# Mixer 0's input, gate, query and key projections by one level of Strassen's scheme, with the value projection first

### What does this kernel compute?

```python
def mixer_ab(h, w_in, conv_w, conv_b, w_a, b_a, w_x, b_x, lam, rel_bias, w_out):
    z = h @ w_in                                   # 512 x 1024 @ 1024 x 2560
    xa, ga, q, k, v = jnp.split(z, [512, 1024, 1536, 2048], axis=-1)
    ya = rg_lru(causal_depthwise_conv(xa, conv_w, conv_b), w_a, b_a, w_x, b_x, lam) * jax.nn.gelu(ga)
    yb = chunked_rel_attention(q.reshape(hs), k.reshape(hs), v.reshape(hs), rel_bias)
    return jnp.concatenate([ya, yb], axis=-1) @ w_out
# then a mixture of 32 experts (layer 0), another mixer and 32 experts (layer 1)
```

### Which lines change?

Each of the four projections becomes two units of 256 output channels. A unit's weights (1024 x 256) and `xT` (1024 x 512) are seen as 2 x 2 blocks, and the unit's 2 x 2 blocks of output come from seven products of blocks (4 matmuls of 256 columns each) in place of eight. GpSimd makes the five sums of weight blocks of a unit, VectorE the five sums of `xT` blocks once, in part in place after the values are done. Products go to three banks: X (two products, side by side), Y (two, and later two more added into the same bank, "Y2"), Z (one). ScalarE keeps X in SBUF; VectorE joins X, Y, Z and Y2 into the four blocks of output. The value projection stays as it was but comes first, its weights in four loads. The small gate products are put between units 3 and 5, GpSimd's copy of `x` comes ahead of its masks, and the output weights are loaded when the last units leave their slots.

```diff
+UNITS = 8
+UNIT_OF = {"xa": 0, "ga": 2, "q": 4, "k": 6}
+W_SLOT, V_SLOT = (0, 1, 2, 0, 1, 2, 0, 1), 2
...
+        def w_raw(u):
+            return ring[:, W_SLOT[u], 0:2048].rearrange("p (c n) -> p c n", c=NC)
+        def w_new(u, i):
+            return ring[:, W_SLOT[u], 2048 + 512 * i:2560 + 512 * i].rearrange("p (c n) -> p c n", c=KH)
+        def w_form(u, form):
+            raw = w_raw(u)
+            return {"11": raw[:, 0:KH, 0:P], "22": raw[:, KH:NC, P:2 * P], "5": raw[:, KH:NC, 0:P],
+                    "2": raw[:, 0:KH, P:2 * P], "1": w_new(u, 0), "6": w_new(u, 1), "7": w_new(u, 2)}[form]
+        def kept_sums(u):
+            return ring[:, W_SLOT[u], 3584:4096].rearrange("p (b t) -> p b t", b=2)
         m0 = carve(slots(6, 2), [("q", (4, T)), ("k", (4, T)), ("strip", (4, T)), ("wa", (4, P)),
...
+                  "3": xT[:, 0:KH, H2:T], "4": xT[:, KH:NC, 0:H2]}
         m1 = carve(slots(6, 2), [("q", (2, T)), ("kk", (2, T)), ("b", (2, T)), ("v", (2, T)), ("sg", (2, T)),
                                  ("e", (2, T)), ("qk", (2, T)), ("attn", (2, T))])
...
         for m in range(4):
-            bk.add(("ra", m), 4 + m % 2)
-            bk.add(("ix", m), 6 + m % 2)
-        for name, first in (("k", 0), ("v", 4)):
-            for m in range(4):
-                bk.add((name, m), first + m)
+            bk.add(("v", m), 4 + m)
+        for u in range(UNITS):
+            for k, job in enumerate(("X", "Y", "Z")):
+                bk.add((job, u), 3 * (u % 2) + k)
+            bk.add(("Y2", u), 3 * (u % 2) + 1)
+        for m in range(4):
+            bk.add(("ra", m), 6)
+            bk.add(("ix", m), 7)
         for n in range(NA + 2):
             for z in range(2):
...
+            for i in range(4):
+                sp.dma_start(wblock(V_SLOT, NC)[:, 2 * i:2 * i + 2, :],
+                             ab_w_in[0][256 * i:256 * i + 256, 2048:2560].rearrange("(c p) n -> p c n", p=P)
+                             ).then_inc(v_in[i], 16)
+            unit_load(0)
+            unit_load(1)
             sp.wait_ge(diag_zero, 2)
...
-            last_of = [("xa", 3), ("ga", 3), ("q", 3), ("k", 3), ("v", 3)]
-            for i in range(3, 7):
-                wait_full(sp, last_of[i - 3])
-                w0_load(i)
+            for m in range(4):
+                wait_full(sp, ("v", m))
+            unit_load(2)
+            for u in range(3, UNITS):
+                wait_full(sp, ("Z", u - 3))
+                unit_load(u)
+            for nb in range(2):
+                wait_drained(sp, ("Y2", UNITS - 3 + nb))
+                out_load(nb)
...
+            def project_values():
+                for i in range(4):
+                    pe.wait_ge(v_in[i], 16)
+                    for m in range(4):
+                        job = ("v", m)
+                        if i == 0:
+                            opens(job)
+                        for c in (2 * i, 2 * i + 1):
+                            mm = nc.tensor.matmul(bank(job)[:], xT[:, c, m * P:(m + 1) * P], wblock(V_SLOT, NC)[:, c, :],
+                                                  start=(c == 0), stop=(c == NC - 1))
+                        if i == 3:
+                            fills(mm, job)
+            def product(dst, u, w, b, start, stop, late=False):
+                for c in range(KH):
+                    mm = nc.tensor.matmul(dst, w_form(u, w)[:, c, :], x_form[b][:, c, :], start=(start and c == 0),
+                                          stop=(stop and c == KH - 1), skip_group_check=late)
+                return mm
+            def unit_main(u, first=True, rest=True):
+                if first:
+                    s, k = w0_in[u]
+                    pe.wait_ge(ring_in[s], 16 * k)
+                    X = opens(("X", u))
+                    pe.wait_ge(forms_ready, 5 * u + 2)
+                    product(X[:, 0:H2], u, "5", "22", True, False)
+                    pe.wait_ge(forms_ready, 5 * u + 4)
+                    fills(product(X[:, H2:T], u, "2", "11", False, True), ("X", u))
+                if rest:
+                    if u == 0:
+                        pe.wait_ge(x_formed, 5)
+                    Y = opens(("Y", u))
+                    product(Y[:, 0:H2], u, "11", "3", True, False)
+                    fills(product(Y[:, H2:T], u, "22", "4", False, True), ("Y", u))
+                    Z = opens(("Z", u))
+                    pe.wait_ge(forms_ready, 5 * u + 5)
+                    fills(product(Z[:, 0:H2], u, "1", "1", True, True), ("Z", u))
+            def unit_late(u):
+                Y = opens(("Y2", u))
+                product(Y[:, 0:H2], u, "6", "6", False, False, True)
+                fills(product(Y[:, H2:T], u, "7", "7", False, True, True), ("Y2", u))
+            def gates(m):
+                if m == 0:
+                    pe.wait_ge(diag_in, 64)
+                pe.wait_ge(xc_ready, m + 1)
+                for name, w in (("ra", m0["wa"]), ("ix", m0["wx"])):
+                    dst = opens((name, m))
+                    fills(nc.tensor.matmul(dst[:], w[:, m, :], m0["xc"][:, m, :], start=True, stop=True), (name, m))
...
-            proj0(2, "q")
-            pe.wait_ge(diag_in, 64)
-            for m in range(4):
-                pe.wait_ge(xc_ready, m + 1)
-                for name, w in (("ra", m0["wa"]), ("ix", m0["wx"])):
-                    dst = opens((name, m))
-                    fills(nc.tensor.matmul(dst[:], w[:, m, :], m0["xc"][:, m, :], start=True, stop=True), (name, m))
-            proj0(3, "k")
-            proj0(4, "v")
+            project_values()
+            unit_main(0)
+            for u in range(1, 4):
+                unit_main(u)
+                unit_late(u - 1)
+            gates(0)
+            unit_main(4, rest=False)
+            gates(1)
+            unit_main(4, first=False)
+            gates(2)
+            unit_late(3)
+            gates(3)
+            for u in range(5, UNITS):
+                unit_main(u)
+                unit_late(u - 1)
+            unit_late(UNITS - 1)
             scores(0)
             early = {0: [(0, 0), (0, 1)], 1: [(1, 0), (1, 1)], 2: [(2, 0)], 3: [(2, 1)], 4: [(3, 0)], 5: [(3, 1)],
...
+            def keep_sums(u):
+                job = ("X", u)
+                wait_full(act, job)
+                drains(A(kept_sums(u), bank(job)[:].rearrange("p (b t) -> p b t", b=2), ACT.Copy,
+                         scale=0.125 if u // 2 * 2 == UNIT_OF["q"] else 1.0), job)
+            def gate_values(m):
                 for name, dst, b in (("ra", "r", "b_a"), ("ix", "i", "b_x")):
                     wait_full(act, (name, m))
                     drains(A(m0[dst][:, m, :], bank((name, m))[:], ACT.Sigmoid, bias=at[b][:, m:m + 1]), (name, m))
-            act.wait_ge(h_made, NT)
+            for u in range(4):
+                keep_sums(u)
+            gate_values(0)
+            keep_sums(4)
+            for m in range(1, 4):
+                gate_values(m)
             act.wait_ge(cl_ready, 2)
             for m in range(4):
                 wait_drained(act, ("ra", m))
                 A(m0["a"][:, m, :], m0["r"][:, m, :], ACT.Exp, scale=cl[:, 0, m:m + 1]).then_inc(rg_a, 1)
             act.wait_ge(rg_a, 4)
+            keep_sums(5)
             for m in range(4):
                 A(m0["r"][:, m, :], m0["r"][:, m, :], ACT.Tanh, scale=cl[:, 1, m:m + 1]).then_inc(rg_t, 1)
             act.wait_ge(gelu_in, 1)
             A(m0["xa"][:, :, 0:T], m0["xa"][:, :, 0:T], ACT.Tanh, scale=GELU_B).then_inc(gelu_t, 1)
-            for m in range(4):
-                wait_full(act, ("k", m))
-                drains(A(m0["k"][:, m, :], bank(("k", m))[:], ACT.Copy), ("k", m))
+            keep_sums(6)
             act.wait_ge(rg_m2, 1)
             A(m0["xc"], m0["xc"], ACT.Sqrt).then_inc(rg_m, 1)
-            for m in range(4):
-                wait_full(act, ("v", m))
-                drains(A(m0["v"][:, m, :], bank(("v", m))[:], ACT.Copy), ("v", m))
+            keep_sums(7)
...
+            def unit_forms(u):
+                slot, n = w0_in[u]
+                pool.wait_ge(ring_in[slot], 16 * n)
+                if u >= 3:
+                    wait_full(pool, ("Y2", u - 3))
+                f = lambda form: w_form(u, form)
+                g.tensor_tensor(f("7"), f("5"), f("22"), ALU.add).then_inc(forms_ready, 1)
+                pool.wait_ge(forms_ready, 5 * u + 1)
+                g.tensor_tensor(f("5"), f("5"), f("11"), ALU.add).then_inc(forms_ready, 1)
+                g.tensor_tensor(f("6"), f("2"), f("11"), ALU.add).then_inc(forms_ready, 1)
+                pool.wait_ge(forms_ready, 5 * u + 3)
+                g.tensor_tensor(f("2"), f("2"), f("22"), ALU.add).then_inc(forms_ready, 1)
+                g.tensor_tensor(f("1"), f("11"), f("22"), ALU.subtract).then_inc(forms_ready, 1)
+            unit_forms(0)
+            unit_forms(1)
...
+            for u in range(2, UNITS):
+                unit_forms(u)
...
+            dve.wait_ge(vec_in, 16)
```

(148 more changed lines are left out.)

13 lines of the change are left out of this document (1 added, 12 removed).

### What did one profiled run look like?

One profiled execution on the slowest core, in us unless ns is written; L12 is line 12 of the kernel. 1 busy time (PEld: TensorE's weight loads), 2 busy tenths in 40 slices (PEclk: granted clock), 3 DMA queues, 4 the chain that ended last, 5 costly groups with the idle time before them and its releaser, 6 DMA issues.

```text
span 1591.2 us, 26973 instructions
## 1 busy us (share of the span) xinstructions
PE 1540.1 (97%) x11592; PEld 793.3 (50%) x11592; DVE 553.2 (35%) x1277; ACT 346.0 (22%) x577; POOL 211.1 (13%) x256
## 2 busy tenths in 40 slices
PE   7999999999999999898999999999999999999987
PEld 4444555544444444443566666646544444444442
DVE  4222635322222222225244444445322222222225
ACT  3131621010000000003444555432010000000003
POOL 5000000000000000000244444420010000000000
PEclk9999999999999999999999999999999999999999
DMA  8621056999999999997421112115999999999996
GB/s 301 248 75 53 27 224 260 401 413 427 427 426 426 427 427 426 427 420 308 182 84 54 54 60 94 61 45 233 359 408 428 427 426 426 427 426 427 426 421 257
DMA packets 59403, 472.22 MB, mean 297 GB/s; under 512 B 12929, under 2 KB 12937, under 8 KB 31376
## 3 DMA queue, kind: packets, MB, share of 16 engines
q1 hardware_dynamic: 54336, 462.51, 70.5%
q0 software_dynamic: 4800, 7.87, 1.3%
q10 hardware_dynamic: 144, 0.05, 0.0%
HBM read 452.03 MB, written 24.27 MB: 299 GB/s over the span
## 4 chain that ended last, share of the span: by engine, by line
PE 49%; DMA 3%; DVE 1%; issue 1%; ACT 1%; POOLq 0%; SPq 0%; DVEq 0%; ACTq 0%
PE ps L828 13%; PE ps L663 11%; PE ps L1069 11%; PE ps L843 6%; PE ps L628 3%; DMA sb_ring<-in_w_up_dram 2%; PE ps L1087 2%; DMA sb_ring<-expert_rows 1%; PE ps L834 1%; PE ps L993 0%; PE ps L1128 0%; DVE sb_h L2033 0%; PE ps L1004 0%; ACT sb_work L1203 0%; PE ps L1096 0%
## 5 line engine op out<-in xcount | busy, mean ns | idle before, releaser
L828 PE MATMUL ps<-sb_ring,sb_work 128*56 128x512 f32 x2048 | 453.2, 595 | 18.3 <-issue 15.2
L828 PEld LDWEIGHTS ps<-sb_ring,sb_work 128*56 128x56 f32 x2048 | 147.6, 130 | 310.6 <-issue 310.3
L843 PE MATMUL ps<-sb_ring,sb_work 128*56 128x512 f32 x1024 | 230.9, 593 | 0.6 <-DMA sb_ring<-in_w_down_dram 0.6
L663 PE MATMUL ps<-sb_work,sb_h 128*64 128x112 f32 x4096 | 223.8, 263 | 0.0
L663 PEld LDWEIGHTS ps<-sb_work,sb_h 128*64 128x64 f32 x4096 | 206.1, 139 | 34.3 <-issue 30.8
L1491 POOL DMA_INDIRECT expert_rows<-sb_work,sb_ri x60 | 54.9, 915 | 1118.3 <-DVE sb_work L1883 720.5
L1874 DVE TENSOR_TENSOR sb_work<-sb_work,ps 56x512 f32<-56x512 f32 x64 | 70.0, 1093 | 322.3 <-ACT sb_work L1306 322.2
L1069 PE MATMUL ps<-sb_work,sb_ring 128*128 128x512 f32 x384 | 172.3, 603 | 2.0 <-ACT sb_work L1203 2.0
L1306 ACT ACTIVATE sb_work<-ps 56x512 f32<-56x512 f32 x64 | 37.7, 589 | 437.4 <-PE ps L828 437.4
L843 PEld LDWEIGHTS ps<-sb_ring,sb_work 128*56 128x56 f32 x1024 | 67.2, 130 | 113.4 <-issue 112.3
L1321 ACT ACTIVATE sb_work<-ps 56x512 f32<-56x512 f32 x60 | 35.5, 591 | 393.1 <-PE ps L843 355.4
(11 more groups left out here) (240 smaller groups left out, 1214.3 us busy)
## 6 DMA issues: line engine op xcount, KB each, us to landing
sb_ring<-in_w_down_dram SPq DMA_DIRECT2D x62, 2048.0 KB, 25.4
sb_ring<-in_w_gate_dram SPq DMA_DIRECT2D x54, 2048.0 KB, 21.9
sb_ring<-in_w_up_dram SPq DMA_DIRECT2D x54, 2048.0 KB, 26.4
sb_ring<-in_w_gate_dram SPq DMA_DIRECT2D x18, 1024.0 KB, 25.4
sb_ring<-in_w_up_dram SPq DMA_DIRECT2D x18, 1024.0 KB, 27.8
sb_ring<-in_c_w_in_dram SPq DMA_DIRECT2D x8, 2048.0 KB, 12.0
sb_ring<-in_ab_w_in_dram SPq DMA_DIRECT2D x5, 2048.0 KB, 15.1
expert_rows<-sb_work SPq DMA_DIRECT2D x2, 4096.0 KB, 20.4
```

Source lines behind the costliest of these rows:

```text
L663: mm = nc.tensor.matmul(dst[64 * z:64 * z + 64], a[:, 64 * z:64 * z + 64], b, start=start, stop=stop)
L828: mm = nc.tensor.matmul(dst[64 * z:64 * z + CAP, :], me["xgT"][:, j, c, q * CAP:(q + 1) * CAP], wblock(slots[z], NC)[:, c, :], start=(c == ...
L843: mm = nc.tensor.matmul(dst[64 * z:64 * z + CAP, :], src[:, c * CAP:(c + 1) * CAP], wblock(slots[2], FC)[:, c, z * 512:(z + 1) * 512], sta ...
```

### How fast was the old version?

| | |
|---|---|
| three runs | 1588.66, 1589.89, 1593.15 us |
| profiled execution | span 1591.2 us from first to last instruction; no time of its own is recorded beside it |
| TensorE clock granted, mean | 0.995 of full speed |
| TensorE busy | 1540.1 us (97%) |
| VectorE, ScalarE, GpSimd busy | 553.2, 346.0, 211.1 us |
| first projection matmul, first score matmul | 14.86 us, 159.23 us |
| DMA | 472.22 MB, 297 GB/s over the span |

### What was expected?

TensorE was taken to set the time until the attention: 13.8 us saved on records plus 1.88 us at the start made 15.7 us, of which VectorE's chain left 10, giving 1580.0 us, between 1574 and 1589.

### Faster or slower?

The kernel needs nearly the same time, 0.35% more.

The changed kernel takes 1595.89 us (median of four runs, 1593.62 to 1598.73) against 1589.62 us before: 6.3 us more. The ratio is 1.0035, with a 95% interval of 1.0018 to 1.0052. The profiled execution itself took 1593.74 us, with a span of 1592.0 us. The span of the profiled execution before was 1591.2 us. It happens to hold two stretches of half TensorE clock in the experts that the one after lacks (the windows of 5 us from 1110 and from 1545 us were granted 0.70 and 0.66 of the full clock), which cost it about 3.2 us by that estimate. So the stages are compared by their own times, not by the two spans.

A forecast was written before the change was run, and what follows sets the result against it.

The forecast's parts named there:

- The weight load hides behind 256 columns, so a record takes half its time: Changed projections on TensorE: 448 records at 0.2155 us take 96.5 us in place of 110.3, 13.8 us less.
- TensorE then runs from the first projection to the scores without a gap: Projections on TensorE: no new waits, since GpSimd's sums stay ahead; the scores could begin near 143.5 us, before 159.23.
- GpSimd's sums: Weight sums of each unit: five at about 1.35 us, 6.7 us in all, under the unit's 12 us on TensorE.
- Values first, in four pieces, removes the 1.88 us of waiting at the start: Start of the projections on TensorE: loading the values first in four pieces should remove 1.88 us without weights.
- VectorE's chain gives part of the gain back: Before the attention: VectorE's steps, scans and product end near 149.7 us, so softmax comes 10 us earlier, not 15.7.
- What comes behind the attention shifts as a whole: Attention and experts should shift whole, by 10 us, since the experts' weight transfers wait for slots the attention frees.

### Why was the prediction wrong?

The forecast was 1580 us, 10 us less than before; measured were 1595.89 us, 6.3 us more than before. **The main cause: the projections do run 13.0 us shorter on TensorE, but 17.6 us of later start, new waits and half clock come with them, and the forecast had only 5.7 us of these.** Half clock means that TensorE was granted 1.2 in place of 2.4 GHz. The 17.6 us are 3.8 us of later start, 6.0 us at the third unit of 256 output channels (a wait of 4.2 us for its weights and 1.8 us of half clock), and 7.8 us in front of the attention (a longer wait for VectorE, 5.6 us, and 2.2 us of half clock). The sum, +4.6 us, is the shift of the last products of the attention stage (216.08 to 220.67 us).

Term by term, the forecast of -10 us and the +4.6 us of the trace lie 14.6 us apart: 5.7 us at the start (forecast 1.9 us earlier, measured 3.8 us later), 6.0 us at the third unit and 2.2 us of half clock in front of the attention (both at nothing in the forecast), and 0.8 us because the saving was 13.0 and not 13.8 us. The wait for VectorE alone came out as forecast (5.6 for 5.7 us). Of the 6.3 us by which the medians differ, the other 1.7 us are not traced to a cause; they lie within the interval of the ratio (0.18% to 0.52%, or 2.9 to 8.3 us). With the late start and the wait at the third unit undone together, the kernel took 1585.97 us, 0.31% below the kernel before (interval 0.20% to 0.41%).

Point by point:

- *The weight load hides behind 256 columns, so a record takes half its time.* Right. A unit of 56 records takes 12.09 us (116.17 to 128.26 us in the trace after), 0.216 us a record, where 0.2155 was forecast; the weight load beside a record took 0.190 us (median), so it hides with little to spare. The saving is 0.8 us smaller than forecast because the replaced records took 109.9 us of the timeline before, not the 110.3 us of their busy time, and the new ones take 97.0 us, not 96.5.
- *TensorE then runs from the first projection to the scores without a gap.* Wrong, and by a little the costlier of the two main steps that failed. The forecast weighed GpSimd's sums (1.26 us each where nothing disturbs them, 1.35 forecast), but not when their weights arrive. The third unit's weights go into the slot of the values, and their load stands in SyncE's program behind an 8 MB zero fill and 32 small loads; it was issued at 63.1 us, 17 us after the slot was free. Before, too, the fourth weight load went out only at 69 us, behind the same transfers, but TensorE asked for it at 104 us. With the unit loads alone moved ahead of these transfers, the wait disappeared and the ratio to the kernel before fell from 1.0035 to 0.9994, 6.5 us.
- *Values first, in four pieces, removes the 1.88 us of waiting at the start.* Wrong: the start moved 3.8 us the other way. Before, VectorE had finished the transposed activations only at 14.2 us, so no more than 0.7 us of that wait was the weights' to give back; after the change TensorE's start waits for VectorE and no longer for weights. And GpSimd's copies of `x`, which the change puts ahead of the masks, run beside VectorE's normalization: two of its four 128x1024 steps took 2.02 and 2.36 us in place of 0.75 and 0.80. The diff showed the move, and the forecast passed over it. With this move alone in the kernel before, the first projection started 3.25 us later and the kernel took 1597.82 us, ratio 1.0041. "SBUF — State Buffer" of the Trainium skill, section "Who interferes with whom", names this: a `tensor_scalar` that uses both of VectorE's ports shares one pair with GpSimd, and whoever comes second is blocked until the other is done. The trace agrees in that the last of the four steps, begun at 13.17 us, ended about 0.5 us behind the last copy (14.97 us), where such a step takes 0.75 us alone; which ports it used, no trace shows. With the copies put back in the changed kernel TensorE started at 15.27 us, 3.4 us earlier; the remaining 0.4 us are open (`x` itself reached ScalarE later, at 5.5 us in place of 4.4).
- *VectorE's chain gives part of the gain back.* Right in size: it was to end 6.2 us behind the first scores, and the first softmax step came 6.25 us behind them (162.23 less 155.98). What was missing is the half clock after that wait. The second scores and the first output products took 5.43 us in place of 3.19. In the kernel that took 1585.97 us they took 5.51 us. With six matmuls that nothing reads put into its wait they were back at 3.19 us, and the scores behind them came 2.3 us earlier; that gain is shown in the trace, and the kernel's time (1584.54 us, a ratio of 0.9962 against 0.9969 without them) is too coarse to confirm it.
- *What comes behind the attention shifts as a whole.* Right: the shift is 4.6 us at the third scores (163.28 to 167.87 us), still 4.6 us where the rest of the output projection starts (216.08 to 220.67 us), and 4.4 us behind the experts of layer 0, where mixer 1's first projection starts (747.19 to 751.55 us).

The losses were not independent. With only the copies put back, the start was 3.4 us earlier, and the wait for the third unit's weights grew from 4.2 to 10.1 us: the kernel took 1596.46 us, no gain. Only with the loads moved as well did the start count: by about 4 us against the kernel with the loads alone, of which 3.0 us are the start itself; the rest comes from half clock, of which the kernel with the loads alone had 1.6 us more in the value projection and 0.9 us less in front of the attention. That a better order on VectorE would save more was argued and not shown. With the scans simply put ahead of the last unit's steps in the kernel that took 1585.97 us, TensorE waited 2.1 us for a bank that VectorE emptied later, and the ratio, 0.9963 (1585.07 us) against 0.9969, did not change beyond its interval.

### What carries over to other kernels?

When a change shortens the engine that sets the time, list for every input of the new stage when its transfer is issued, not only how long the transfer and the arithmetic take: the queue's order, which did no harm in the old order of use, is part of the cost. Look at everything that the diff moves, small copies too, and ask which engine runs beside them at their new place. And after several new waits in a row, undoing one may give nothing, because the next absorbs it; undo them together before judging.

### What was not expected of the hardware?

- GpSimd copies of 128x1024 floats stretched VectorE's `TENSOR_SCALAR` of 128x1024 from 0.75 us to as much as 2.50 us (in the kernel before with only the copies moved), though they write different tiles; the four copies themselves took 9.5 us in place of 8.0. Later in the changed kernel, three of VectorE's products of 128x2048 took 3.17 to 3.34 us beside GpSimd's sums, where one alone takes 2.29 us. It is not always VectorE that pays: a fourth product, begun at 116.12 us, took 2.28 us, and the GpSimd sum that began with it took 3.43 us in place of 1.26.
- TensorE's waits of 2.1 to 10.1 us up to the second scores were each followed by half clock (1.2 GHz) within the next records; in the one before the attention, four records took 3.70 us in place of 1.98. Behind waits of 0.77 us and, within the attention, 1.51 us it stayed full. At the start, gaps of about 0.5 us between the transposes and 1.1 to 1.6 us behind them were followed by half clock in the values with the unit loads alone moved (29.35 us for their 64 records) and not in the changed kernel (27.70 us). The Trainium skill ("TensorE: Matmul & The Clock Gate", section "What's actually happening") names these two levels, and the granted clock in the traces agrees: in the changed kernel it was 1.00 from 80 to 90 us, where TensorE has no wait, and 0.66 from 160 to 170 us, across the end of the wait in front of the attention.
